# Old expert pairs moved from the last two marks of the first picks to the half and first query chunk

**Profile.** How to read it: one execution, slowest core, us unless ns; L and a number is a source line. 1 busy time by engine, 2 the same in 40 slices (tenths; PEclk the granted TensorE clock), 3 DMA queues, 4 the chain that set the end, 5 groups by cost and what they waited for, 6 DMA issues and landing times.

```text
span 3077.1 us, 37938 instructions
## 1 busy us (share of the span) xinstructions
PE 2349.0 (76%) x11834; PEld 1326.2 (43%) x11834; DVE 2243.2 (73%) x5679; ACT 1127.4 (37%) x3546; POOL 1185.2 (39%) x1028
## 2 busy tenths in 40 slices
PE   8987788858798777887778778886877768785555
PEld 7755445524365333543345443542435424351111
DVE  5577766986679765897668966699667976678745
ACT  4133533254333633235322353224432354323222
POOL 0033453344433454234532345234443344434443
PEclk9999999889899898988989899988989889887777
DMA  8199999999999999999999999999999999999997
GB/s 362 70 387 417 420 419 397 413 411 416 420 413 417 420 421 420 389 411 419 409 419 407 417 416 411 413 401 416 420 420 405 418 415 419 420 375 421 421 421 324
DMA packets 190584, 1233.18 MB, mean 401 GB/s; under 512 B 23848, under 2 KB 23976, under 8 KB 56240
## 3 DMA queue, kind: packets, MB, share of 16 engines
q0 software_dynamic: 147456, 1073.81, 84.4%
q1 hardware_dynamic: 40752, 151.86, 12.5%
q10 hardware_dynamic: 2176, 5.10, 0.4%
HBM read 1226.23 MB, written 4.46 MB: 400 GB/s over the span
## 4 chain that ended last, share of the span: by engine, by line
DVE 33%; PE 29%; DMA 21%; issue 7%; ACT 7%; POOL 2%; another core or an unknown queue 1%; DVEq 0%; SPq 0%; POOLq 0%; ACTq 0%
DMA ring<-in_uv,expert_used 20%; DVE ring L1971 14%; PE expert_sum L1094 12%; PE bank L673 8%; POOL ring L595 2%; ACT diag L1437 2%; PE bank L680 2%; DVE arena L1579 2%; PE bank L662 2%; DVE conv L1599 1%; DMA chunk<-in_weights 1%; DVE arena L1594 1%; DVE arena L1588 1%; DVE arena L1904 1%; DVE arena L1907 1%
## 5 line engine op out<-in xcount | busy, mean ns | idle before, releaser
L595 POOL DMA_INDIRECT ring<-in_uv,expert_used x1024 | 1185.0, 1157 | 1861.3 <-PE expert_sum L1094 1352.2
L1094 PE MATMUL expert_sum<-ring,diag 128*64 128x512 f32 x4096 | 1187.9, 709 | 624.3 <-ACT diag L1437 616.4
L1971 DVE CUSTOM_DVE_ANT_0 ring<-ring,x_pair 128x1024 f32<-128x1024 f32 x1024 | 1224.6, 1223 | 431.3 <-DMA ring<-in_uv,expert_used 420.6
L1094 PEld LDWEIGHTS expert_sum<-ring,diag 128*64 128x64 f32 x4096 | 311.0, 154 | 1245.6 <-issue 1230.6
L1430 ACT ACTIVATE h_raw<-h_raw 128x2 f32<-128x2 f32 x512 | 104.1, 203 | 1414.2 <-DVE h_raw L1971 1389.8
L1437 ACT ACTIVATE diag<-const,h_raw 128x64 f32<-128x64 f32 x1024 | 292.8, 333 | 10.3 <-PE expert_sum L1094 10.3
L1433 ACT ACTIVATE h_raw<-h_raw,gate_used 128x1 f32<-128x1 f32 x1024 | 245.6, 286 | 16.7
L673 PEld LDWEIGHTS bank<-oT,chunk 128*128 128x128 f32 x1232 | 140.8, 192 | 17.0 <-issue 17.0
L673 PE MATMUL bank<-oT,chunk 128*128 128x128 f32 x1232 | 146.6, 277 | 0.0
L1579 DVE MAX8 arena<-arena 128x8 f32<-128x128 f32 (+1 forms) x384 | 104.3, 326 | 29.2 <-ACT arena L1376 23.4
L662 PE MATMUL bank<-chunk,oT 128*128 128x256 f32 x464 | 111.7, 392 | 0.0
(11 more groups left out here) (294 smaller groups left out, 2686.5 us busy)
## 6 DMA issues: line engine op xcount, KB each, us to landing
chunk<-in_weights SPq DMA_DIRECT2D x221, 512.0 KB
ring<-in_weights SPq DMA_DIRECT2D x17, 1024.0 KB, 23.8
ring<-in_uv,expert_used POOLq DMA_INDIRECT x1024
chunk<-in_weights SPq DMA_DIRECT2D x4, 1024.0 KB, 19.5
x<-in_x SPq DMA_DIRECT2D x8, 512.0 KB
o_cat<-in_xT SPq DMA_DIRECT2D x7, 512.0 KB, 13.8
out<-oT ACTq DMA_DIRECT2D x7, 512.0 KB
xT_even<-in_xT SPq DMA_DIRECT2D x4, 512.0 KB
```

What stands on the lines that cost most here:

```text
L595: pool.indirect_dma_start(out=place(n, j), out_offset=None, in_=io["uv"], in_offset=bass.IndirectOffsetOnAxis(ap=expert_used[:, j:j + 1], ...
L1094: mm = pe.matmul(expert_sum[i][c * SPAN:(c + 1) * SPAN, :], diag[:, (j % DIAGS) * SPAN:(j % DIAGS + 1) * SPAN], place(n, j)[:, D + i * 512 ...
L1971: dve.tensor_tensor_reduce(u, u, x_pair[:, (j % 2) * D:(j % 2 + 1) * D], 1.0, 0.0, ALU.mult, ALU.add, h_raw[:, j:j + 1]).then_inc(dotted.s ...
```

**Timings so far.**

- median of 3 runs: 3079.18 us (3077.71 to 3083.05)
- profiled execution: its time, its span: 3078.92 us, 3077.1 us
- TensorE matmul busy: 2349.0 us (76%)
- VectorE busy: 2243.2 us (73%)
- ScalarE, GpSimd busy: 1127.4 us (37%), 1185.2 us (39%)
- moved by DMA: 1233.18 MB, mean 401 GB/s
- of it the gathers: 1073.81 MB
- mean granted TensorE clock: 0.882 of full speed
- VectorE idle ahead of L1971, most of it on gathers: 431.3 us

**Computes.**

```python
def one_block(xb):                                   # L = 128 tokens
    q = (xb @ w_query).reshape(L, PEER_HEADS, 2, PEER_QUERY_DIM // 2)
    s = jnp.einsum('lhpd,hpkd->lhpk', q, sub_keys)
    vals, idx = lax.top_k(s, K)                      # K = 16
    cand = (vals[..., 0, :, None] + vals[..., 1, None, :]).reshape(L, PEER_HEADS, K * K)
    cidx = (idx[..., 0, :, None] * PEER_N_KEYS + idx[..., 1, None, :]).reshape(L, PEER_HEADS, K * K)
    best, pos = lax.top_k(cand, K)
    expert = jnp.take_along_axis(cidx, pos, axis=-1)
    gate = jax.nn.softmax(best, axis=-1)
    h = jax.nn.gelu(jnp.einsum('ld,lhkd->lhk', xb, expert_u[expert]), approximate=False)
    return jnp.einsum('lhk,lhkd->ld', (h * gate).astype(xb.dtype), expert_v[expert])
```

**Modification.** At the mark `half_q` (behind the first of the query chunks of the first picks) and at `qu0` (behind the whole first query chunk and its key scores) two old pairs are worked off instead of one; at `rest0` and `pick0` none instead of one. Seven pairs stand at the seven marks as before, and nothing else differs.

```diff
 EARLIER = dict(
 ...
-    scale1=1, shift1=1, x1_T=1, half_q=1, qu0=1, top0=1, more0=1, sel0=1, rest0=1, pick0=1,
+    scale1=1, shift1=1, x1_T=1, half_q=2, qu0=2, top0=1, more0=1, sel0=1, rest0=0, pick0=0,
 )
```

**Estimate beforehand.** The prediction took transfers to bound the kernel, falling off only at block turns. Indices 7 to 9 us late, less relief, gave 5 us net for each of seven turns, 35 us, so 3114 us in all, range 3084 to 3145.

**Outcome.** New time over old: 1.0102, so slower.

The kernel with the change takes 3110.24 us (3108.12 to 3116.01) against 3079.6 us (3077.71 to 3083.05) of the kernel before, a ratio of 1.0102 with a 95% interval of 1.0087 to 1.0117: 30.6 us slower. The forecast was 3114 us, with a range from 3084 to 3145.

What follows compares the result with a forecast made beforehand.

Steps and rivals of the forecast that it cites:

- transfers bound the kernel and fall off only at the turn: Whole kernel: transfers limit it, near 417 GB/s except at block turns, where GpSimd waits 132.0 us in seven waits.
- the write would come behind row 128 by its product, half a selection and the index steps, 9 us: Before the index write: product 1.2 us, second half of the selection some 2, index steps 5.8; 9 us after row 128.
- row 128 would land 5 to 7 us behind row 126 as met before, and the write come 7 to 9 us late: End of the old gathers: row 128 lands at 893 to 895 us, indices come at 902 to 904 instead of 894.9.
- relief: At the turn: last gathers issued up to 8 us sooner, and projection weights fill a little of the hole.
- The net of 5 us a turn, 35 in all: Seven turns between blocks: late indices less the offsets cost 5 us each, 35 us in all; first block unchanged.
- pairs moved to the half chunk and the query chunk would meet rows that had not landed: Early marks take pairs 58 to 61; pair 61's second row landed at 873.8 us, VectorE's first search began at 863.0.
- The way to the other side: At the turns: gathers land in time, index write 2 us sooner, holes shrink, 3065 us; faster by over 0.2% given 0.09.

**Why the prediction was right, and where its sizes were off.**

The main cause: the change puts the last old pair ahead of the index write, so the indices of the new block wait for the very last old row, and while VectorE then goes on to compute them the transfers, which bound this kernel, have no gathers left and only weight loads to bring. The index write starts 57.4 us instead of 51.3 us behind the last step of the block's first norm (6.1 us later), the first new gather starts 6.1 us later too, and each block takes 371.7 us instead of 367.7. A kernel with the order of before, in which nothing but the first new gather was held until that same point (59.2 us against 59.0), took 3111.1 us, a ratio of 1.0102; the change has 3110.2 us and 1.0102.

**That transfers bound the kernel and fall off only at the turn** held. The bytes are the same in both (1233.18 MB), and the slices off the turns stay at 406 to 421 GB/s. The period grew by 4.0 us and the shortfall of the transfers against 418 GB/s by 3.7 us a block; with the same bytes the two must go together, but the shortfall sits at the turn, where it grew from 2.9 to 8.1 us. And in another run a late first new gather was enough, with nothing else changed, to make the same time. The Trainium skill, "DMA: Bandwidth & Descriptors", section Specifications, puts the ceiling of the fabric behind a core's sixteen DMA engines at 435 GB/s; the trace agrees in that its plateau, 418 to 421, stands close under it. The Trainium skill, "Perfetto Trace Analysis", section Optimization Strategy under Identifying Performance Opportunities, says to find the gaps of the most contended engine and what semaphore ends them; here that is the DMA, and the gap ends with the write of the indices: GpSimd's waits for it rose from 132.0 to 225.0 us.

**That the write would come behind row 128 by its product, half a selection and the index steps, 9 us,** held: 8.15 us to the start of the write and 0.72 us for the write itself. With the last pair alone moved ahead, at the mark just in front of the index steps, the kernel took 3106.0 us against 3080.6 (ratio 1.0085, 1.0068 to 1.0102), with the write as late as in the change (57.3). So this one pair alone costs 25 us, where the whole change costs 31.

**That row 128 would land 5 to 7 us behind row 126 as met before, and the write come 7 to 9 us late,** was a little too much. In the second turn it landed 48.8 us behind the last step of the norm, which is 891.5 us on the clock of the trace before, against a forecast of 893 to 895. The write came 5.5 us late in that turn and 6.1 in the mean. With the marks of the kernel before and only the first new gather held, row 128 landed 50.5 us behind that step, which is 893.2 us on that clock. So the spacing was read well, and what the forecast left out of the landing is that the last gathers are issued sooner. It counted them only as relief, up to 8 us sooner (measured: 7.4). But row 128 lands only 1.7 us sooner (49.2 against 50.9 us, mean of the turns): in the third turn it takes 23.8 us from issue to landing instead of 18.7.

**The net of 5 us a turn, 35 in all,** measured 30.6 us in all, 4.4 a turn; by the traces 4.0 in each of the first six and 6.8 in the last with what follows it. The mis-sized term is this one: the delay of the write was taken 1 to 3 us too long. Its relief was named (sooner last gathers, weights in the hole) but not worked out, and the traces allow it. GpSimd's wait grew by 13.3 us a turn, but for most of it old gathers are still landing. From the landing of row 128 to the first new gather it is 9.8 us with the change and, with the landing as in the run with the old marks, 2.0 us before: 7.8 us more without a gather on its way. Weight loads run in that time. The 15 us around the hole of the third turn (1265 to 1280 us) moved 3.35 MB where the plateau would have moved 6.27:

```profile
q1 hardware_dynamic: 1105, 3.03, 60.2%
q0 software_dynamic: 48, 0.30, 4.9%
```

The columns are packets, MB and share of the engines' time; q1 is the queue of the weight loads and q0 that of the gathers. So weight loads carried nearly half of the plateau, 202 of 418 GB/s, and an estimate from these numbers gives 7.8 x (1 - 202 / 418) = 4.0 us a turn. In the last turn that queue moved only 1.02 MB in such 15 us, and this is the turn that cost most. The first microseconds of delay are also not paid in full: with the new gather alone held back by 2.6 us, a block took 1.0 us longer, and with 6.3 us, 4.2 us.

**That pairs moved to the half chunk and the query chunk would meet rows that had not landed** held: the first search starts at 31.1 instead of 20.4 us. The forecast put no price on it by itself, and it has one, though not where one would look. With the two doublings alone, their pairs taken from the marks `more0` and `sel0`, and the last two marks as before, the index write started only 0.5 us late, and the kernel still took 3092.4 us against 3080.6 (ratio 1.0046, 1.0029 to 1.0062). There TensorE frees the ring's last places 7.6 us sooner, the old rows are all there some 1.2 us sooner, and the old sums are read 2.0 us later. Which of these two carries the 12 us was not told apart, so the cause of this part stays open. The prices do not add: 25 us for the last pair and 12 for the early doublings, alone, and 31 together. That both widen the same hole would explain it, but no run shows it by itself.

**The way to the other side**, a write 2 us sooner, was not seen: it came 6.1 us later. Nor would a sooner write alone have given the gain that went with it. With two old pairs behind it the write came 5.7 us sooner than in the kernel before, and the kernel took 3085.6 us against 3080.6 (ratio 1.0012, 1.0000 to 1.0025): the ten places of the ring fill, in the third turn the eleventh gather waits 14.89 us for the first own pair where it waited 10.16 before, and the hole stands there instead (0.9 us lost at the turn, 4.2 behind it).

**What to carry to other kernels.**

Where transfers bound a kernel whose gathers need computed indices, look at the one instruction that writes the first indices, and keep ahead of it only work whose data land well before; work on the last rows in flight belongs behind it, so that the index computation runs while they land. A wait moved earlier on VectorE can vanish into later waits and still cost something, here 12 us whose cause stayed open: look at the bytes' rate in short stretches around the turn, and not at the waits alone. Other transfers that can run in the hole, here the weight loads, decide how much of a longer wait is paid. And a start of new gathers can only be bought up to what the ring holds until its first places come free.

**What the runs showed of the hardware.**

Ten gathers of 1 MB each are issued 1.24 us apart (in GpSimd's timeline 0.94 us for one and 0.30 between), twice as fast as they land: in the second turn after the change, the waits of VectorE put rows 2.5 us apart from 855 to 865 us, where the weights' queue moved 0.23 of 4.22 MB, and mostly 3.5 to 3.8 us apart from 865 to 880 us, where it moved 1.34 of 6.28 MB. The Trainium skill, "DMA: Bandwidth & Descriptors", section Queues, rings and completion order, says that each DMA engine goes round-robin between the queues that it has work for. The trace agrees in that both queues move bytes in the same stretches while the sum stays at 415 to 424 GB/s; in what order an engine serves them no run here shows. A gather that is issued sooner need not land sooner by as much: the last old ones, issued 7.4 us sooner with the change, landed 1.7 us sooner than in the run with the old marks. After a hole the stretches of 5 us reach 423 to 433 GB/s for about 10 us, so next to nothing of a hole is caught up.
